# The second block's mixer: step order by tables in place of a plain rotation

### What does this kernel compute?

```python
def hybrid_mixer(x, w_in, ...):                       # x: 1 x 256 x 1024, float32
    proj = x @ w_in
    y_a = rwkv7_mixer(proj[..., :OFF_MOBA], ...)      # recurrence over 256 tokens, 8 heads of 64
    q, k, v = jnp.split(proj[..., OFF_MOBA:OFF_SSM], 3, axis=-1)
    y_b = moba_attention(heads(q), heads(k), heads(v))
    y_c = s5_mixer(proj[..., OFF_SSM:OFF_GATE], ...)  # complex diagonal recurrence, then a gated unit
    gates = jax.nn.sigmoid(proj[..., OFF_GATE:] + gate_b).reshape(Bsz, L, N_BRANCHES, D_MODEL)
    merged = (gates[..., 0, :] * (y_a @ w_up_rwkv)
              + gates[..., 1, :] * (y_b @ w_up_moba)
              + gates[..., 2, :] * (y_c @ w_up_ssm))
    return merged @ w_out
```

### What was edited?

`weave` gets a string of digits for each engine: each digit names the generator that takes the next step. What is left when the string ends goes on in the old circle. In the mixer of the second block the three strings cover every step. The instructions, their operands, the banks and the waits of each generator are the same as before; only the order between generators differs.

```diff
-def weave(*programs):
-
+def weave(*programs, turns=""):
+
+    for turn in turns:
+        yield from some_steps(programs[int(turn)], 1)
     left = list(programs)
     while left:
         for program in list(left):
...
+MIXER_TURNS = {
+    "tensor": ("1101202120020122021010212010021121112200012010201202102210101220012010120101120122201220210120002212"
+               "0201112011210201201220210001120122010121001221202112012200001122012211002002210120121101100210010000"
+               "0000000"),
+    "vector": ("1011000101010101010001110011111000001101100100111010100101010001110011100101001101110101100010001011"
+               "0010101110010010110101001101000100000000000"),
+    "scalar": ("1201201122000120120111220200210122100210112020220111121020200121022020021210210211211002001011112101"
+               "0200211222220220000110120121210120020001111111220210201222210002012222100010121201202100121000000000"
+               "1000"),
+}
...
 def second_block_tensor(c, s):
     yield from join_tensor(c, s)
-    yield from weave(rwkv_branch_tensor(c, s), side_branches_tensor(c, s), gates_ahead_tensor(c, s))
+    yield from weave(rwkv_branch_tensor(c, s), side_branches_tensor(c, s), gates_ahead_tensor(c, s),
+                     turns=MIXER_TURNS["tensor"])
...
-    yield from weave(rwkv_branch_scalar(c, s), side_branches_scalar(c, s), gates_ahead_scalar(c, s))
+    yield from weave(rwkv_branch_scalar(c, s), side_branches_scalar(c, s), gates_ahead_scalar(c, s),
+                     turns=MIXER_TURNS["scalar"])
...
-    yield from weave(rwkv_branch_vector(c, s), side_branches_vector(c, s))
+    yield from weave(rwkv_branch_vector(c, s), side_branches_vector(c, s),
+                     turns=MIXER_TURNS["vector"])
```

### What did one profiled run look like?

How to read it: one execution, slowest core, us unless ns; L and a number is a source line. 1 busy time by engine, 2 the same in 40 slices (tenths; PEclk the granted TensorE clock), 3 DMA queues, 4 the chain that set the end, 5 groups by cost and what they waited for, 6 DMA issues and landing times.

```text
span 1662.6 us, 22787 instructions
## 1 busy us (share of the span) xinstructions
PE 1518.9 (91%) x9409; PEld 1292.9 (78%) x9409; DVE 1007.0 (61%) x1258; ACT 786.5 (47%) x1146; POOL 232.3 (14%) x337
## 2 busy tenths in 40 slices
PE   4988999999988999998998897889879899999997
PEld 4977889898987889997887786668768766666664
DVE  6567766566674664445365426875335666767676
ACT  3556464445556564554452312323201566666662
POOL 5322100000242000002781001210001000000000
PEclk9899999999999999999999897989859999999999
DMA  9865278776572165554432140202204389998982
GB/s 348 261 231 190 86 252 281 257 265 216 172 276 64 41 213 187 183 188 135 157 112 94 51 114 26 77 26 77 102 1 166 149 324 350 338 349 339 345 323 102
DMA packets 134589, 310.39 MB, mean 187 GB/s; under 512 B 6239, under 2 KB 99766, under 8 KB 114902
## 3 DMA queue, kind: packets, MB, share of 16 engines
q1 hardware_dynamic: 130326, 299.18, 50.8%
q0 software_dynamic: 3584, 8.71, 2.1%
q10 hardware_dynamic: 576, 1.05, 0.2%
HBM read 307.87 MB, written 1.05 MB: 186 GB/s over the span
## 4 chain that ended last, share of the span: by engine, by line
PE 74%; DVE 15%; ACT 6%; issue 2%; DMA 1%; POOL 1%; SPq 0%; DVEq 0%; ACTq 0%; POOLq 0%
PE bank L262 14%; PE bank L263 14%; PE bank L264 14%; PE bank L3758 7%; PE bank L303 4%; PE bank L2246 4%; PE bank L2547 2%; DVE ada L595 2%; PE bank L1128 2%; PE bank L1775 1%; PE bank L548 1%; PE bank L2672 1%; DMA weights<-in_w_up 1%; PE bank L3062 1%; DVE x L1154 1%
## 5 line engine op out<-in xcount | busy, mean ns | idle before, releaser
L338 DVE TENSOR_TENSOR mlp_weights_lo<-weights,mlp_weights_hi 128x2048 fp32r<-128x2048 f32 x64 | 146.5, 2291 | 62.2 <-ACT mlp_weights_hi L328 61.3
L262 PE MATMUL bank<-mlp_in_hi,mlp_weights_hi 128*128 128x256 f32 x512 | 145.1, 283 | 2.2 <-DVE mlp_in_lo L734 2.2
L328 ACT ACTIVATE mlp_weights_hi<-weights 128x2048 fp32r<-128x2048 f32 x64 | 121.9, 1908 | 49.8 <-issue 46.6
L264 PE MATMUL bank<-mlp_in_hi,mlp_weights_lo 128*128 128x256 f32 x512 | 144.9, 283 | 0.0
L263 PE MATMUL bank<-mlp_in_lo,mlp_weights_hi 128*128 128x256 f32 x512 | 144.9, 283 | 0.0
L3758 PE MATMUL bank<-weights,expert_hT 128*128 128x512 f32 x280 | 125.9, 592 | 0.5 <-ACT expert_hT L3808 0.5
L262 PE MATMUL bank<-expert_pair_hi,x_block_hi 128*128 128x512 f32 x280 | 113.2, 404 | 1.0 <-issue 1.0
L264 PE MATMUL bank<-expert_pair_hi,x_block_lo 128*128 128x512 f32 x280 | 109.7, 392 | 0.0
L263 PE MATMUL bank<-expert_pair_lo,x_block_hi 128*128 128x512 f32 x280 | 109.5, 391 | 0.0
L3722 DVE TENSOR_TENSOR expert_pair_lo<-expert_raw,expert_pair_hi 128x2048 fp32r<-128x2048 f32 x36 | 81.0, 2288 | 39.7 <-ACT expert_pair_hi L3713 39.7
L595 DVE SCALAR_TENSOR_TENSOR ada<-weights,cond,ada 128x2048 f32<-128x2048 f32 x42 | 100.1, 2384 | 2.1 <-DMA weights<-in_w_ada 1.5
(11 more groups left out here) (750 smaller groups left out, 3790.1 us busy)
## 6 DMA issues: line engine op xcount, KB each, us to landing
weights<-in_w_ada SPq DMA_DIRECT2D x48, 1024.0 KB, 5.1
weights<-in_w_in SPq DMA_DIRECT2D x45, 1024.0 KB, 5.3
weights<-in_expert_w_down SPq DMA_DIRECT2D x35, 1024.0 KB, 6.7
weights<-in_w_up SPq DMA_DIRECT2D x32, 1024.0 KB, 5.6
weights<-in_w_down SPq DMA_DIRECT2D x32, 1024.0 KB, 5.2
expert_raw<-in_expert_w_gate SPq DMA_DIRECT2D x18, 1024.0 KB, 4.9
expert_raw<-in_expert_w_up SPq DMA_DIRECT2D x18, 1024.0 KB, 6.2
weights<-in_expert_w_gate SPq DMA_DIRECT2D x17, 1024.0 KB, 4.9
```

The lines of the kernel that those rows point to most:

```text
L262: pe.e.matmul(out, lhsT[0], rhs[0], start=start, stop=False)
L264: return pe.e.matmul(out, lhsT[1], rhs[0], start=False, stop=stop)
L328: act.e.activation(self.of(n)[0], ring.view(name), ACT.Copy).then_inc(*act.mark(*self.key, "high", n))
L338: dve.e.tensor_tensor(lo, ring.view(name), hi.bitcast(F32), SUB).then_inc(*dve.mark(*self.key, "low", n))
```

### How long did it take before?

| | |
|---|---|
| time, median of 3 runs | 1658.87 us (1657.02 to 1659.18) |
| the profiled execution's own time | 1663.86 us |
| its span | 1662.6 us |
| PE busy | 1518.9 us (91%) |
| DVE busy | 1007.0 us (61%) |
| ACT busy | 786.5 us (47%) |
| chain that ended last, by engine | PE 74%; DVE 15%; ACT 6%; issue 2% |
| mean granted TensorE clock | 0.946 of full speed |

### What was expected?

TensorE was taken as the mixer's bound, though about 54 of 440 us idle. Up to 6 us from the first-powers waits and about 2 at the tail make 8, plus 1 for unfollowed holes and clock: 1650 us, range 1635 to 1664.

### Faster or slower?

New time over old: 0.9852, so faster.

| | before | after |
|---|---|---|
| time, median | 1659.03 us (1657.02 to 1663.1) | 1636.59 us (1632.7 to 1637.04) |
| ratio | | 0.9852, 95% interval 0.9831 to 0.9874 |
| span of the profiled execution | 1662.6 us | 1635.3 us |
| mean granted TensorE clock in it | 0.946 | 0.958 |

The change makes the kernel faster by 22.4 us. In the two profiled executions the difference is 27.3 us of span, since the one of before (1663.86 us) lies above its median; sizes read from these two traces are by some 5 us in all larger than the gain of the medians.

What follows compares the result with a forecast made beforehand.

Steps and rivals of the forecast that it cites:

- That TensorE is the bound and only its idle time and low clock can be won: Mixer: TensorE busy 385.78 of 440 us; only the about 54 us idle and its low clock can be won or lost.
- The two waits for the first powers, up to 6 us: First ladder products of both halves: waits summing to 9.3 us, shortened by gates ahead and an s5 step moved behind.
- The tail, 2 us: Mixer's end: both glu halves back to back, so ScalarE's 0.85 and VectorE's 1.24 us lie under TensorE work; about 2 us.
- 1 us more for the holes that I did not follow and for the clock: Allowance of 1 us on top of the 8 us, for mixer holes not followed and the clock.
- That the strings' runs of one generator would cost: Runs such as four rwkv steps at the ladder's start expose evacuations, about 1.2 us at some eight places: 1668 us; slower 0.21.

### Why was the prediction right in kind and wrong in size?

The prediction was 1650 us, 9 us faster; the time is 1636.59 us, 22.4 us faster, ratio 0.9852 (0.9831 to 0.9874). It lies just inside the range, whose lower end was 1635 us.

**The main cause.** The new order, with all three engines' strings together, shortens TensorE's waits in the mixer at several places, and such a wait costs twice: once as idle time, once through matmuls at the lower clock behind it. From its first projection to the output projection the mixer shrank from 470.0 to 440.4 us in the profiled executions: 12.5 us less idle TensorE time and 17.1 us less time for the same matmuls, with the mean granted clock up from 0.89 to 0.93. That the second part comes from the waits and does not merely stand beside them was tried: filling two waits of the old kernel (3.97 and 5.39 us) with products that nobody reads made it 5.0 us faster (1653.87 us; ratio 0.9976, 0.9956 to 0.9997), the eight products behind each falling from 3.8 to 2.05 us. Only these two waits were tested in this way.

**That TensorE is the bound and only its idle time and low clock can be won: right.** Both were won, the clock's part being the larger.

**The two waits for the first powers, up to 6 us: right.** Gate tiles now stand ahead of them, and the waits fell from 9.3 to 0.8 us. TensorE's order is enough for that: with its string alone they were 0.47 and 0.97 us, 3.97 and 5.39 before. But that kernel took 1650.53 us (0.9952, 0.9925 to 0.9979), a third of the gain. In the second half, to which the prediction counted the 6 us, the way from the end of the first half to `glu` became 7.3 us shorter, clock included. The hole ahead of the second ladder was only partly emptied: TensorE does a half tile of gates more in it and is idle for 8.05 us instead of 11.0, since an s5 product now waits 5.8 us there.

**The tail, 2 us: mis-sized.** The two `glu` pieces do run back to back, and the ScalarE and VectorE work behind them (0.84 and 1.22 us) lies under TensorE work, but for 0.38 us. From `glu` to the first `chunk` 5.0 us were won, not 2: TensorE's idle time fell by 2.4 us, most of it a 2.0 us wait for the copies of `G12`, and the stretch ran at 0.96 of the clock in place of 0.91.

**"1 us more for the holes that I did not follow and for the clock": the step that failed.** The clock alone was worth 17 us in the mixer of the two traces, and two causes that were not followed turned out to be worth about 7 us each, their share of the clock included:

- ScalarE's string starts the s5 angles ahead of the last two chunk evacuations. Before, ScalarE stood 5.43 us at such an evacuation that TensorE hadn't produced, with the evacuation of a gate tile behind it, for which TensorE stood 5.97 us. With these evacuations put back to the old order that wait was there again and the kernel took 1643.63 us, 7.0 us more.
- VectorE's string puts the attention's scores of the first half ahead of copies and masks that aren't ready. With its first 60 digits in the old circle VectorE stood 5.72 us at such a copy, TensorE waited 4.0 us for the attention's scores in one piece, the first ladder came 7.3 us later than in the changed kernel, and the kernel took 1643.22 us, 6.6 us more.

**That the strings' runs of one generator would cost: not where it was feared.** The four ladder steps in a row at the second ladder's start ran in 7.14 us without a wait. A price was paid at the mixer's start: TensorE waits 4.2 us for the first low-rank inputs, which it did not before, its longest wait for split weights grew from 1.8 to 3.8 us, and the stretch to the first half's transposes is 2.8 us longer. The gains outweigh it.

**The strings are not worth a sum of parts.** TensorE's alone gave 8.3 us (1658.85 - 1650.53), with ScalarE's 7.1, with VectorE's 12.1, with both 22.4. ScalarE's string is worth nothing that can be measured while VectorE's is missing, although the 5.97 us wait that it removes is gone there too, and 10 us once VectorE's is there. Its trace shows a part of the reason: the s5 angles, which the string is there to start sooner, began only 2.4 us sooner after the mixer's first projection than in the old kernel, against 14.7 us with all three strings, and other waits of TensorE were longer than with its string alone (6.5 us in place of 4.0 for the attention's scores, 2.7 in place of 1.4 for the first powers, 4.2 us anew for the first low-rank inputs), at a mean clock of 0.89 in the mixer, no higher than before. That these waits make up the whole difference is not shown.

The Trainium skill, in "TensorE: Matmul & The Clock Gate", section "Terms", puts the penalty of throttled time at that time multiplied by the share of the clock that is missing. An estimate by it from the mean clocks (0.891 and 0.934 to three places) is 51 us before and 29 us after in the mixer, 22 less; the trace has 17.1 us less busy time. The measurement decides: the mean clock holds low-clock time in which TensorE is idle as well, and counted over its busy time alone the same sum gives 17.4 us.

### What carries over to other kernels?

When in-order engines run several woven programs, an order has to be judged on all of them at once: an engine that stands at one program's instruction holds up the others' evacuations, and the wait appears on a third engine. Look for each wait of the bounding engine at what stands *behind* the blocked instruction in the releaser's queue, and put work that is ready ahead of it; half a tile of independent matmuls in front of a known wait covered it here. A TensorE wait is to be priced with the slower matmuls that follow it, which the trace shows as the same instruction at two durations.

### What was not expected of the hardware?

The clock's share of the gain was larger than the idle time's: here 17.1 against 12.5 us in the mixer of the two traces. The time of one program also varies together with the clock: the ten executions with TensorE's string alone ran from 1640.87 us at a mean granted clock of 0.960 to 1658.6 us at 0.947, with the same instructions in the same order. And useless matmuls paid: 34 products of the identity made a kernel 5.0 us faster.
